# A norm factor applied behind the matmuls, and three tiles run chunk by chunk

## The diff under test

The gain of the second norm (pre_ffn) still multiplies the residual, but its factor (one number per token) is applied behind the matmuls: VectorE multiplies each gate tile's output by it before the SiLU, and each down chunk's output by it at the evacuation, which ScalarE made before. The first three gate and up tiles are run together, chunk by chunk, as the chunks of the residual come; the sum of the squares for the factor stands after the fourth tile. ScalarE squares projection outputs chunk by chunk, VectorE adds chunks 0 to 5 into two, and TensorE sums those and the last two after the last tile, rather than pair by pair between the tiles.

```diff
+OPENING = 3
...
+        def down_last(j):
+            return T_DOWN + (j * FC + FC - 1) // DC
...
@@ -670,25 +676,30 @@
                 if u >= len(units):
                     mixed_high(u - len(units))
 
-            def take_outputs(r0, last_tile):
-
-                for j in range(DC):
-                    evacuate(last_tile(j), lin_out[:, j, :], bank[(r0 + j) % 4][:, 0:N2])
-                    if j % 2:
-                        act.wait_ge(s["proj_evacuated"], r0 + j + 1)
-                        square(squares[:, j - 1:j + 1, 0:N2], lin_out[:, j - 1:j + 1, :])
-
-            def resid_squares(before):
+            def square_output(r0, j):
+
+                act.wait_ge(s["proj_evacuated"], r0 + j + 1)
+                square(squares[:, j, 0:N2], lin_out[:, j, :])
+
+            all_features = (rstd, bank[7][:, 0:N2], N2, D)
+            for j in range(DC):
+                evacuate(T_OUT1 + j, lin_out[:, j, :], bank[(R_OUT1 + j) % 4][:, 0:N2])
+                square_output(R_OUT1, j)
+            factors(all_features)
+
+
+            def opening_highs(gain):
+
                 for q in range(4):
-                    act.wait_ge(s["resid_set"], before + q + 1)
+                    act.wait_ge(s["resid_set"], q + 1)
+                    for c in (2 * q, 2 * q + 1):
+                        ins = nc.scalar.activation(x_high[:, c, 0:N2], resid[:, c, 0:N2], ACT.Identity, scale=vcols(gain)[:, c:c + 1])
+                    ins.then_inc(s["x_high_set"], 1)
                     square(squares[:, 2 * q:2 * q + 2, 0:N2], resid[:, 2 * q:2 * q + 2, 0:N2])
 
-            all_features = (rstd, bank[7][:, 0:N2], N2, D)
-            take_outputs(R_OUT1, lambda j: T_OUT1 + j)
-            factors(all_features)
-            resid_squares(0)
-            factors(all_features)
-            x_highs(normed, N2, 4)
+            opening_highs("pre_ffn")
+            high_to(T_FFN + OPENING + 1)
+            factors((rstds[1], bank[7][:, 0:N2], N2, D))
 
 
             def ffn_rounded(j):
@@ -697,18 +708,20 @@
 
             for j in range(FC):
                 high_to(T_FFN + 2 * j + LEAD + 1)
-                if j >= 4:
-                    act.wait_ge(s["ffn_low_set"], j - 3)
-                act.wait_ge(s["tile_used"], T_FFN + 2 * j + 1)
-                nc.scalar.activation(silu_sb[:, j % 4, :], bank[2 * (j % 4)][:, 0:N2], ACT.Silu).then_inc(s["silu_set"], 1)
+                act.wait_ge(s["gate_scaled"], j + 1)
+                nc.scalar.activation(silu_sb[:, j % 4, :], silu_sb[:, j % 4, :], ACT.Silu).then_inc(s["silu_set"], 1)
                 high_to(T_FFN + 2 * j + LEAD + 2)
                 if j:
                     ffn_rounded(j - 1)
             ffn_rounded(FC - 1)
             log_exp_tables()
-            take_outputs(R_DOWN, lambda j: T_DOWN + (j * FC + FC - 1) // DC)
+            for j in range(DC):
+                high_to(down_last(j) + 1 + LEAD)
+                square_output(R_DOWN, j)
             factors(all_features)
-            resid_squares(4)
+            for q in range(4):
+                act.wait_ge(s["resid_set"], 4 + q + 1)
+                square(squares[:, 2 * q:2 * q + 2, 0:N2], resid[:, 2 * q:2 * q + 2, 0:N2])
             factors(all_features)
 
 
@@ -836,6 +849,26 @@
             def sum_pair(q, n):
                 sum_squares(bank[7][:, 0:n], [squares[:, 2 * q + c, 0:n] for c in range(2)], last=(q == 3), first=(q == 0))
 
+            squares_summed = [0]
+
+            def sum_summed(chunks, first, last=False):
+
+                squares_summed[0] += 1
+                pe.wait_ge(s["squares_summed"], squares_summed[0])
+                for n, c in enumerate(chunks):
+                    ins = nc.tensor.matmul(bank[7][:, 0:N2], ones[:, :], squares[:, c, 0:N2], start=(first and n == 0), stop=(last and n == len(chunks) - 1))
+                if last:
+                    ins.then_inc(s["norm_summed"], 1)
+
+            def sum_output_squares():
+
+                sum_summed((0, 1), first=True)
+                squared[0] += DC
+                pe.wait_ge(s["squared"], squared[0] - 1)
+                nc.tensor.matmul(bank[7][:, 0:N2], ones[:, :], squares[:, 6, 0:N2], start=False, stop=False)
+                pe.wait_ge(s["squared"], squared[0])
+                nc.tensor.matmul(bank[7][:, 0:N2], ones[:, :], squares[:, 7, 0:N2], start=False, stop=True).then_inc(s["norm_summed"], 1)
+
             def bank_free(r):
                 if r >= 4:
                     pe.wait_ge(s["proj_evacuated"], r - 3)
@@ -979,20 +1012,32 @@
 
             for j in range(DC):
                 linear(R_OUT1 + j, T_OUT1 + j, N2, 1 if j == 0 else None)
-                if j in (3, 5, 7):
-                    sum_pair((j - 3) // 2, N2)
-            sum_pair(3, N2)
-            stay_warm(bank[5], 4)
-            for q in range(4):
-                sum_pair(q, N2)
-            stay_warm(bank[5], 3)
-
-
-            for j in range(FC):
-                for side in range(2):
-                    if side == 0 and j >= 4:
-                        pe.wait_ge(s["ffn_act_set"], j - 3)
-                    layer(bank[2 * (j % 4) + side], T_FFN + 2 * j + side, N2, 2 if j + side == 0 else None)
+            sum_output_squares()
+            stay_warm(bank[5], 5)
+
+
+            def ffn_bank(i):
+                return bank[i % 8]
+
+            tiles = [split_tile(T_FFN + i) for i in range(OPENING)]
+            for c in range(DC):
+                if c % 2 == 0:
+                    pe.wait_ge(s["x_low_set"], 4 * 2 + c // 2 + 1)
+                xh, xl = x_high[:, c, 0:N2], x_low[:, c, 0:N2]
+                for i, (high, low) in enumerate(tiles):
+                    nc.tensor.matmul(ffn_bank(i)[:, 0:N2], cut_cols(high, c), xh, start=(c == 0), stop=False)
+                    nc.tensor.matmul(ffn_bank(i)[:, 0:N2], cut_cols(high, c), xl, start=False, stop=False)
+                    ins = nc.tensor.matmul(ffn_bank(i)[:, 0:N2], cut_cols(low, c), xh, start=False, stop=(c == DC - 1))
+                    if c == DC - 1:
+                        ins.then_inc(s["tile_used"], 1)
+            squared[0] += 4
+            for i in range(OPENING, N_FFN):
+                j, side = divmod(i, 2)
+                if i == OPENING + 1:
+                    sum_summed((0, 1), first=True, last=True)
+                if side == 0 and j >= 4:
+                    pe.wait_ge(s["ffn_act_set"], j - 3)
+                layer(ffn_bank(i), T_FFN + i, N2)
             pe.wait_ge(s["ffn_act_set"], FC)
             for j in range(DC):
                 b = bank_free(R_DOWN + j)
@@ -1360,6 +1401,18 @@
                 c = 4 * kind + 2 * g
                 nc.vector.tensor_copy(mixed[:, c:c + 2, q0:q0 + P], attend_bank(u)[:, 0:2 * P].rearrange("p (c q) -> p c q", q=P)).then_inc(s["mixed_set"], 1)
 
+            squared_before = [4]
+
+            def add_output_squares(j):
+
+                dve.wait_ge(s["squared"], squared_before[0] + j + 1)
+                if j == 3:
+                    step(nc.vector.tensor_tensor(squares[:, 0:2, 0:N2], squares[:, 0:2, 0:N2], squares[:, 2:4, 0:N2], ALU.add))
+                if j == 5:
+                    settle()
+                    nc.vector.tensor_tensor(squares[:, 0:2, 0:N2], squares[:, 0:2, 0:N2], squares[:, 4:6, 0:N2], ALU.add).then_inc(s["squares_summed"], 1)
+                    squared_before[0] += DC
+
             def add_normed(gain):
 
                 for q in range(5):
@@ -1383,11 +1436,35 @@
                     take_mixed(u - 2)
                 if u >= len(units):
                     x_low_pair(1, u - len(units), mixed, N2)
+            low_to(T_OUT1 + 3 + LEAD)
+            add_output_squares(3)
+            low_to(T_OUT1 + 5 + LEAD)
+            add_output_squares(5)
             low_to(T_FFN + LEAD)
             dve.wait_ge(s["rstd_set"], 2)
-            add_normed("post_mix")
-            dve.wait_ge(s["rstd_set"], 3)
-            layer_input(2, "pre_ffn", resid, normed, N2)
+
+            def opening_lows(k, gain, q):
+
+                dve.wait_ge(s["x_high_set"], 4 * k + q + 1)
+                for c in pair(q):
+                    ins = nc.vector.scalar_tensor_tensor(out=x_low[:, c, 0:N2], in0=resid[:, c, 0:N2], scalar=vcols(gain)[:, c:c + 1],
+                                                         in1=x_high[:, c, 0:N2].bitcast(F32), op0=ALU.mult, op1=ALU.subtract)
+                ins.then_inc(s["x_low_set"], 1)
+
+            for q in range(4):
+                step(normalise(lin_out, lin_out, "post_mix", pair(q), N2))
+                settle()
+                c = slice(2 * q, 2 * q + 2)
+                nc.vector.tensor_tensor(resid[:, c, 0:N2], resid[:, c, 0:N2], lin_out[:, c, :], ALU.add).then_inc(s["resid_set"], 1)
+                if q:
+                    opening_lows(2, "pre_ffn", q - 1)
+            opening_lows(2, "pre_ffn", 3)
+            low_to(T_FFN + OPENING + 1)
+            dve.wait_ge(s["squared"], squared_before[0] + 4)
+            squared_before[0] += 4
```

(24 more changed lines are left out.)

## The computation

```python
def rms_norm(x, g):
    xf = x.astype(jnp.float32)
    y = xf * lax.rsqrt(jnp.mean(xf * xf, axis=-1, keepdims=True) + EPS)
    return (y * g.astype(jnp.float32)).astype(x.dtype)

# the end of the first block (D_MODEL 1024, D_FF 2816)
h = h + rms_norm(jnp.einsum('blc,cd->bld', mix, w_out[layer]), ln_post_mix[layer])
hn = rms_norm(h, ln_pre_ffn[layer])
gu = jnp.einsum('bld,df->blf', hn, w_gate_up[layer])
ff = jnp.einsum('blf,fd->bld', jax.nn.silu(gu[..., :D_FF]) * gu[..., D_FF:], w_down[layer])
h = h + rms_norm(ff, ln_post_ffn[layer])
```

## Where the time went without the edit

| | |
|---|---|
| time, median of 3 runs | 643.15 us (637.95 to 643.21) |
| span of the profiled execution, slowest core | 637.1 us (cores 616.7 to 637.1) |
| TensorE busy | 508.9 us, 80% |
| VectorE busy | 339.5 us, 53% |
| ScalarE busy | 209.2 us, 33% |
| out projection, end of its last matmul | about 199.6 us |
| gate and up tiles | about 214 to 346 us |
| down projection | about 346 to 411.5 us |
| next input's first matmul | about 427 us |

### Profiler output for the unedited kernel

One profiled execution on the slowest core, in us unless ns is written; L12 is line 12 of the kernel. 1 busy time (PEld: TensorE's weight loads), 2 busy tenths in 40 slices (PEclk: granted clock), 3 DMA queues, 4 the chain that ended last, 5 costly groups with the idle time before them and its releaser, 6 DMA issues.

```text
span 637.1 us, 8298 instructions; the slowest of 8 cores (616.7 to 637.1 us)
## 1 busy us (share of the span) xinstructions
PE 508.9 (80%) x3331; PEld 385.5 (61%) x3331; DVE 339.5 (53%) x691; ACT 209.2 (33%) x384; POOL 106.9 (17%) x140
## 2 busy tenths in 40 slices
PE   5791079989999899999998999979999920156685
PEld 2581079866597699999997999947624510011122
DVE  0740057874334668686787665594312273793322
ACT  2641023485444544444444443451301210100000
POOL 1210010000000001010101000120000047476730
PEclk9696579999899999999999999999956975598898
DMA  8999998700084189999999888696602249999990
GB/s 194 318 50 91 168 297 269 203 30 2 0 265 155 35 245 287 305 284 287 298 312 265 260 284 267 192 325 223 233 0 108 91 104 309 325 323 323 335 369 29
DMA packets 38054, 134.72 MB, mean 211 GB/s; under 512 B 4928, under 2 KB 5312, under 8 KB 37856
## 3 DMA queue, kind: packets, MB, share of 16 engines
q0 software_dynamic: 19616, 71.43, 39.5%
q1 hardware_dynamic: 18000, 62.35, 31.5%
q10 hardware_dynamic: 400, 0.42, 0.3%
HBM read 132.33 MB, written 1.84 MB: 211 GB/s over the span
## 4 chain that ended last, share of the span: by engine, by line
PE 52%; DMA 21%; DVE 15%; issue 4%; POOL 4%; ACT 2%; another core or an unknown queue 1%; SPq 0%; DVEq 0%; POOLq 0%
DMA ada_slots<-w_ada 15%; PE psum L856 7%; PE psum L858 7%; PE psum L857 6%; PE psum L950 4%; PE psum L1199 4%; PE psum L1005 3%; PE psum L1004 3%; PE psum L1006 3%; DMA v_rows<-down_experts,expert 3%; DMA resid<-x_t 2%; DVE ring_low L1232 2%; PE psum L1037 2%; POOL u_rows L530 2%; PE psum L825 2%
## 5 line engine op out<-in xcount | busy, mean ns | idle before, releaser
L856 PE MATMUL psum<-x_high,w_high 128*128 128x256 f32 (+1 forms) x592 | 171.5, 290 | 41.9 <-DVE ring_low L1232 36.0
L858 PE MATMUL psum<-x_high,ring_low 128*128 128x256 f32 (+1 forms) x592 | 169.0, 286 | 0.0
L857 PE MATMUL psum<-x_low,w_high 128*128 128x256 f32 (+1 forms) x592 | 169.0, 285 | 0.0
L856 PEld LDWEIGHTS psum<-x_high,w_high 128*128 128x128 f32 x592 | 114.0, 193 | 48.5 <-issue 42.0
L1232 DVE TENSOR_TENSOR ring_low<-ring,w_high 128x1024 fp32r<-128x1024 f32 x96 | 116.3, 1220 | 36.5 <-ACT w_high L591 36.5
L591 ACT ACTIVATE w_high<-ring 128x1024 fp32r<-128x1024 f32 x96 | 100.9, 1053 | 73.1 <-PE psum L858 27.3
L858 PEld LDWEIGHTS psum<-x_high,ring_low 128*128 128x128 f32 x592 | 114.0, 193 | 0.0
L857 PEld LDWEIGHTS psum<-x_low,w_high 128*128 128x128 f32 x592 | 113.5, 192 | 0.1
L1199 PE MATMUL psum<-v_rows,weighted 128*32 128x512 f32 x128 | 54.3, 687 | 60.7 <-DVE weighted L1663 43.7
L1263 DVE CUSTOM_DVE_ANT_0 ada_slots<-ada_slots,cond 128x1024 f32<-128x1024 f32 x48 | 58.5, 1220 | 70.4 <-DMA ada_slots<-w_ada 70.4
L1199 PEld LDWEIGHTS psum<-v_rows,weighted 128*32 128x32 f32 x128 | 11.6, 118 | 102.7 <-issue 48.4
(11 more groups left out here) (237 smaller groups left out, 536.7 us busy)
## 6 DMA issues: line engine op xcount, KB each, us to landing
ring<-weights SPq DMA_DIRECT2D x110, 512.0 KB, 6.4
ada_slots<-w_ada POOLq DMA_DIRECT2D x48, 512.0 KB, 6.8
late<-weights POOLq DMA_DIRECT2D x12, 512.0 KB, 12.5
ring<-weights_q SPq DMA_DIRECT2D x8, 384.0 KB, 4.6
bias_rows<-bias_vec POOLq DMA_DIRECT2D x3, 512.0 KB, 27.4
small_sb<-small POOLq DMA_DIRECT2D x1, 1536.0 KB, 13.5
resid<-x_t SPq DMA_DIRECT2D x4, 272.0 KB, 7.4
bias<-bias_rows POOLq DMA_DIRECT2D x1, 1088.0 KB, 9.0
```

Source lines behind the costliest of these rows:

```text
L856: nc.tensor.matmul(b[:, 0:n], cut_cols(high, c), xh, start=(c == 0), stop=False)
L857: nc.tensor.matmul(b[:, 0:n], cut_cols(high, c), xl, start=False, stop=False)
L858: ins = nc.tensor.matmul(b[:, 0:n], cut_cols(low, c), xh, start=False, stop=(c == DC - 1))
```

## On the chip

The kernel now needs 2.2% more time.

| | before | changed |
|---|---|---|
| time, median of 4 runs each | 641.49 us (637.95 to 643.21) | 657.04 us (651.26 to 663.39) |
| ratio, with its 95% interval | | 1.0216 (1.0143 to 1.029) |
| span of the profiled execution, slowest core | 637.1 us | 653.0 us |

The changed kernel is slower by 2.2%, about 14 us, where no more than 1% either way was the likeliest. The ratios here, unlike the medians, leave out executions in which some cores show a lower clock for long stretches, which leaves no ratio for two experiments (the factor left out of the gate outputs, and the next tile rounded ahead), and of the second of these only the four cores with a granted clock of 0.89 and above are read.

The account below looks back on a forecast made before the run. TensorE was taken to pace the projections and the feed-forward, with the norms between as a serial chain of ScalarE, TensorE and VectorE. The terms -2.5 - 1.5 - 1.7 + 3.4 gave -2.3 us, so 640.5 us, from 634 to 647.

Parts of the forecast that it names:

- no more than 1% either way: Whole kernel: time within 1% of the kernel before, chance 0.63; faster by over 1% 0.25, slower by over 1% 0.12.
- The feed-forward was to begin 2.5 us earlier: Out projection: two pairs of squares leave TensorE's stream, 1.7 us, and shorter last steps save about 0.8 us.
- The first three tiles run together: Feed-forward opening: tile 4 ends 3.4 us sooner, of which a clock drop in a new 5 us pause takes some 1.5.
- 1.5 us were to be kept over the feed-forward: Feed-forward: of tile 4's 3.4 us gain, 1.5 us counted as kept, since busy DMA engines may hold tiles back.
- The down projection was to lose 1.7 us: Down projection: another two pairs of squares leave TensorE's stream, saving 1.7 us.
- Behind down 3.4 us were to be added: Behind down: third norm's factor used about 6.8 us after the last matmul, where it was 3.4.
- The rival for a slower kernel: Feed-forward: late modulation columns stall TensorE, both new pauses leave it at the lower clock, 650 us; slower by over 1%: 0.12.
- the range: Whole kernel: predicted time 640.5 us, from 634 to 647 us.
- The sum of the prediction: Whole kernel: -2.5 - 1.5 - 1.7 + 3.4 = -2.3 us, giving a predicted 640.5 us.

## Looking back

### Why the prediction was wrong

The main cause: the scaling of the gate outputs made VectorE the engine that paces the feed-forward. A pair of gate and up tiles costs it 5.61 us, 1.01 of them in waits for ScalarE, against TensorE's 5.68. In five of the 22 pairs VectorE makes a second modulation column, and some loads come late; with no slack left, first product to last product took 130.7 us where it took 119.9. With the scaling left out and all else of the change kept, the stretch from the last out matmul to the first down matmul fell from 153.4 to 141.4 us (142.2 before). The second cause, 4.9 us, lies behind the down projection: VectorE makes two modulation columns and three weight remainders between the last evacuation and the third norm; put ahead of that evacuation, they gave 3.9 us back. With both taken out, in a kernel that leaves the scaling of the gate outputs uncomputed, the time was 0.993 of the kernel before, against 1.022 with them.

Step by step:

- The feed-forward was to begin 2.5 us earlier, by pairs of squares taken out of TensorE's stream and a shorter last sum. The mechanism held, the size was a little high: the out projection fell from 26.3 to between 24.5 and 25.2 us, the way from its end to the first product of its norm from 3.3 to 2.7 us.
- The first three tiles run together were to bring the end of tile 4 (counted from 0, the first tile behind the sum of the squares) forward by 3.4 us, with some 1.5 us lost to a lower clock. Tile 4 starts 2.8 us sooner and ends 1.2 us sooner (median of the cores). The lower clock was there: in the 6 us from its start the granted clock was 0.50 to 0.75 over the cores, and over the whole feed-forward TensorE lost about 3 to 5 us to it. But this was the wrong mark: VectorE's first product of SiLU and up output, which needs the factor, comes 22.2 us after the last out matmul where it came at 21.9. The 7.6 us that TensorE gained at the start were never on VectorE's way.
- Of this, 1.5 us were to be kept over the feed-forward, with TensorE as the pace of the tiles. This is the step that failed: 11.2 us were lost. It priced a pair of tiles by TensorE and laid out the new round trip (scaling on VectorE, SiLU on ScalarE, product on VectorE) only for the first pair that needs the factor. The profile before had the numbers for the others: the product, two remainders at 1.14, one column at 1.14 and one activation remainder take VectorE about 4.3 us, the scaling adds 0.4, and the SiLU, now behind the scaling, has to be waited for; the rounding of the next tile, behind that SiLU in ScalarE's queue, has to be waited for as well. A rounding that ran ahead of VectorE before now waits for VectorE in every pair. With the rounding moved ahead of the SiLU, VectorE's wait for it fell from 11 to 0.5 us and the stretch by 6 us. The Trainium skill ("TensorE: Matmul & The Clock Gate", "Architectural detail: the array is 16× 32×32, not 1× 128×128") says that ScalarE and VectorE take their queues strictly in order; the trace agrees, since in each pair looked at the rounding behind the SiLU in the program started 0.3 us after the SiLU's start and never ahead of it.
- The down projection was to lose 1.7 us. The change showed 64.2 us against 64.1, since TensorE stood idle 4.0 us ahead of down and then ran 1.8 us' worth at the lower clock (0.7 before). Without that pause, in the kernel with the gate scaling left out, it was 62.4: the 1.7 us were there.
- Behind down 3.4 us were to be added, as the last evacuation now stands ahead of the columns and remainders. The mechanism was right and the first part too: last down matmul to the third norm's product went from 3.3 to 6.5 us. Missed was what the longer wait does to TensorE: it idled 3.4 us, the clock granted on the slowest core was 0.62 in the 9 us that followed, and the 16 passes of the sum took 6.7 us, for another 1.7. With the two columns and three remainders ahead of the last evacuation the whole stretch went from 19.5 to 15.6 us.
- The rival for a slower kernel, that the longer round trip through the SiLU lets every late modulation column stall TensorE, was close to what happened, and was given too small a chance and too small a price, 650 us. Counted at TensorE's pace, 21 pairs take 119.3 us. VectorE's rows of the changed kernel add up to 130.2 us: 21 pairs of 5.61 us, 117.8 in all, then 5.7 us of second columns and 6.7 us of waits for loads. The loads did not come later: before, VectorE waited 13.7 us for them, and had the slack for most of it. And the range ended at 647 us.

The sum of the prediction, -2.3 us on 643.15, gives 640.85 and not 640.5; beside a miss of some 16 us this is nothing.

The pause ahead of tile 4 (TensorE idle for 4.9 us) looks like the cause in the trace and mostly is not: with it in place and the scaling left out nothing was lost. With it removed and the scaling kept, 6.3 us came back, 2.9 of them because two remainders left VectorE's queue ahead of its pairs; why the waits for loads shrank by 3.3 us is open.

### What to carry to other kernels

Before moving work behind the matmuls, add up one round of the loop on every engine, with the waits that the new order of its queue brings, and compare it with the pace of TensorE; an engine that is 53% busy over the span can have no slack in the loop that matters. An operation that passes from one engine to another and back costs both its own time and the time of all that stands behind it in both queues: put what doesn't depend on it ahead of it. A sooner start of the matmuls is worth little where the first step behind them waits for the same value as before: 7.6 us sooner gave 0.8 us here, with the scaling left out.

### What the runs showed of the hardware

- Short idle stretches of TensorE were paid for twice. On the slowest core the granted clock behind the 4.9 us idle ahead of tile 4, the 4.1 us ahead of down and the 3.4 us ahead of the squares was 0.51, 0.54 and 0.62 in the next windows, and matmuls of 256 columns came every 0.21 us and not every 0.12: the lower of the two levels, 1.2 and not 2.4 GHz. The Trainium skill ("TensorE: Matmul & The Clock Gate", "What's actually happening") says that the clock goes by how busy TensorE has lately been; the trace agrees. How much is lost differs from core to core in one execution: behind tile 4's pause the granted clock was 0.72 to 0.75 on five of the eight.
- A hand-over between VectorE and ScalarE and back, around a SiLU of 256 elements a partition, cost VectorE 0.48 us of waiting, hardly more than the 0.42 us of the SiLU itself. So here the place in the queue costs, and the signal next to nothing.
- When VectorE became slower, its waits for loads became shorter (13.7 to 6.7 us), and when it was made faster again they grew (11.7 us on one core). Before, with a median of 13.7 us of such waits, TensorE had no idle stretch over 1.2 us in the feed-forward on five of the eight cores; in the changed kernel the 6.7 us are a full term of the 130.7.
